# A new opening: half-gated second weight unit, norm gains on ScalarE, the third chunk of x in another place

**Trace summary.** How to read it: one execution, slowest core, us unless ns; L and a number is a source line. 1 busy time by engine, 2 the same in 40 slices (tenths; PEclk the granted TensorE clock), 3 DMA queues, 4 the chain that set the end, 5 groups by cost and what they waited for, 6 DMA issues and landing times.

```text
span 931.7 us, 13258 instructions; the slowest of 8 cores (924.0 to 931.7 us)
## 1 busy us (share of the span) xinstructions
PE 861.6 (92%) x4477; PEld 402.1 (43%) x4477; DVE 502.2 (54%) x785; ACT 307.6 (33%) x464; POOL 50.3 (5%) x89
## 2 busy tenths in 40 slices
PE   1469889999999999999999999999999999999993
PEld 0124334444444444444444444444444444445673
DVE  2744745666866665444854525356853233236856
ACT  3443566566422222222654211111133111111142
POOL 0320010000000000000000000000000000001001
PEclk9689989999999999999999999999999999999997
DMA  8974447646535326736046785333389983435304
GB/s 266 284 203 138 93 104 128 134 115 182 138 115 154 91 46 189 218 55 127 15 94 167 150 197 125 63 59 67 63 187 203 199 165 60 77 63 89 69 19 163
DMA packets 37137, 118.15 MB, mean 127 GB/s; under 512 B 3664, under 2 KB 15184, under 8 KB 31440
## 3 DMA queue, kind: packets, MB, share of 16 engines
q0 software_dynamic: 7776, 48.34, 30.0%
q1 hardware_dynamic: 28752, 68.43, 24.6%
q10 hardware_dynamic: 544, 0.52, 0.2%
HBM read 144.53 MB, written 12.58 MB: 169 GB/s over the span
## 4 chain that ended last, share of the span: by engine, by line
PE 79%; DMA 10%; DVE 5%; issue 3%; ACT 2%; SPq 1%; DVEq 0%; POOL 0%; ACTq 0%; POOLq 0%
PE ps L493 64%; PE ps L620 13%; DMA arena<-wada 4%; DMA outT<-arena 3%; PE ps L545 2%; DMA arena<-w 2%; DMA arena<-xc 1%; DVE arena L998 1%; DVE arena L1067 0%; SPq L1484 0%; DVE arena L1071 0%; DVE arena L1095 0%; DVE arena L1092 0%; ACT L722 0%; DVE arena L1323 0%
## 5 line engine op out<-in xcount | busy, mean ns | idle before, releaser
L493 PE MATMUL ps<-arena 128*128 128x512 bf16 (+1 forms) x3285 | 700.7, 376 | 52.0 <-DVE arena L980 16.4
L493 PEld LDWEIGHTS ps<-arena 128*128 128x128 bf16 x3285 | 321.9, 98 | 429.5 <-issue 68.0
L1169 DVE TENSOR_TENSOR arena<-ps,arena 128x512 bf16<-128x512 f32 x88 | 60.8, 691 | 152.0 <-PE ps L493 121.1
L866 ACT ACTIVATE arena<-ps 128x512 f32<-128x512 f32 x88 | 52.3, 596 | 202.5 <-PE ps L493 185.8
L620 PE MATMUL ps<-arena 128*128 128x512 bf16 (+1 forms) x616 | 116.9, 352 | 0.0
L620 PEld LDWEIGHTS ps<-arena 128*128 128x128 bf16 x616 | 60.3, 98 | 56.4
L891 ACT ACTIVATE arena<-arena 128x512 f32<-128x512 f32 (+2 forms) x40 | 21.8, 546 | 106.8 <-DVE arena L1246 93.5
L1130 DVE TENSOR_TENSOR arena<-ps,arena 128x512 f32<-128x512 f32 x32 | 22.1, 691 | 52.2 <-PE ps L493 50.2
L1398 POOL DMA_DIRECT2D arena<-w x33 | 17.6, 534 | 564.1 <-PE ps L493 463.0
L825 ACT ACTIVATE arena<-ps,arena 128x512 f32<-128x512 f32 x32 | 22.0, 688 | 58.7 <-PE ps L493 56.8
L830 ACT ACTIVATE arena<-ps,arena 128x512 f32<-128x512 f32 x32 | 22.0, 688 | 58.2 <-PE ps L493 58.2
(11 more groups left out here) (90 smaller groups left out, 500.5 us busy)
## 6 DMA issues: line engine op xcount, KB each, us to landing
arena<-w POOLq DMA_DIRECT2D x33, 1024.0 KB, 10.6
arena<-wada SPq DMA_DIRECT2D x40, 512.0 KB, 8.4
arena<-wd POOLq DMA_DIRECT2D x16, 704.0 KB, 7.5
arena<-arena SPq DMA_DIRECT2D x64, 130.0 KB, 2.9
arena<-xc SPq DMA_DIRECT2D x8, 1024.0 KB, 9.9
arena<-xc SPq DMA_DIRECT2D x4, 2048.0 KB, 23.9
outT<-arena SPq DMA_DIRECT2D x18, 256.0 KB, 10.3
arena<-wada SPq DMA_DIRECT2D x16, 256.0 KB, 9.7
```

The lines of the kernel that those rows point to most:

```text
L493: mm = e.matmul(out, lhsT=lt, rhs=rh, start=(i == 0), stop=(i == n - 1))
L866: e.activation(out=sg[i], in_=psum("gg", j, r), func=AF.Silu).then_inc(*sig_of("silu_g", ("sg", j, r), ("freed", "gg", j, r)))
L1169: e.tensor_tensor(out=ff(j, r), in0=psum("gv", j, r), in1=sg[i], op=ALU.mult).then_inc(*sig_of("ff_out", ("ff", j, r), ("freed", "gv", j, r)))
```

**Starting point.**

| | before |
|---|---|
| time, median of 3 runs (lowest to highest) | 932.48 us (932.41 to 935.34) |
| profiled execution: time / span of its slowest core | 933.38 us / 931.7 us |
| PE busy | 861.6 us (92%) |
| VectorE, ScalarE, GpSimd busy | 502.2, 307.6, 50.3 us |
| DMA, GB/s, in the first seven slices of 23.3 us | 266, 284, 203, 138, 93, 104, 128 |
| PE busy, in tenths, in those slices | 1, 4, 6, 9, 8, 8, 9 |
| granted TensorE clock, in tenths, in those slices | 9, 6, 8, 9, 9, 8, 9 |

**Computes.**

```python
c_act = silu(c)
sh1, sc1, gt1, sh2, sc2, gt2 = split(c_act @ w_ada + b_ada, 6)   # 6 x 1024
h = rmsnorm(x, norm1_g) * (1 + sc1) + sh1
conf_in, sc_in, gate_in = split(h @ w_in, [1024, 2560])
# mixer A: convolution module
ua, ub = split(conf_in + b_glu, 2)
u = ua * sigmoid(ub)                                  # 512 channels
u = silu(layernorm(causal_dwconv31(u) + dw_b))
y_a = u @ conf_w_out + conf_b_out
# mixer B: short gated convolution
g_b, g_c, v = split(sc_in, 3)
y_b = (g_b * causal_dwconv3(g_c * v)) @ sc_w_out
# merge, then a dense SwiGLU with its own norm, then a final norm
x = x + gt1 * ((sigmoid(gate_a) * y_a + sigmoid(gate_b) * y_b) @ w_o)
x = x + gt2 * swiglu(rmsnorm(x, norm2_g) * (1 + sc2) + sh2)
return rmsnorm(x, final_g)
```

**Patch.** The vector c arrives as one row of 4 KB; TensorE spreads it over the partitions by a matmul with a row of ones, and silu reads it from PSUM. The factor norm1_g goes into the dot product (as its scalar), and the two additions per channel group that finish gain and shift move from GpSimd to ScalarE. The second weight unit is loaded in two column halves, each in the layout of one pair of blocks, and u(2) waits for the first alone, u(3) for the second alone; both are issued when the scale half of the last pair of w_ada has landed. GpSimd then loads the third unit (slot E) when h of chunk 1 is done, and behind it chunk 2 of x into the place of the w_ada ring. Chunk 3 goes to the same place, loaded once h of chunk 2 is done. The squares of chunks 2 and 3 get a buffer of their own. The shifted copies and the convolution of chunk 0 move ahead of u of chunk 2, and sc(0, 2) ahead of u of chunk 3. The table of convolution taps is built in the opening.

```diff
-O_XST = (M + 16384, M + 32768, O_X, O_S)
+O_XST = (M + 16384, M + 32768, O_S, O_S)
+O_SQ1, O_CROW, O_ONE, O_GB = (O_C32, M + 49280), O_CSQ, O_MEAN, O_SQV2
...
     u(2, 0)
     u(3, 0)
+    s.append(("xsh", 0))
     u(2, 1)
-    s.append(("sq1", 2))
     u(3, 1)
-    sc(0, 0, [("st1", 2), ("h1", 2)])
-    sc(0, 1)
-    s.extend([("xsh", 0), ("stap",)])
+    sc(0, 0, [("sq1", 2)])
+    s.extend([("sc_g", 0, 1), ("st1", 2), ("sc_v", 0, 1), ("h1", 2, 0), ("sc_b", 0, 1)])
+    s.extend([("cv", j, 0) for j in range(4)])
+    s.extend([("h1", 2, 1), ("x3",)])
     u(0, 2)
+    u(1, 2)
     s.append(("sq1", 3))
-    for j in range(1, 4):
-        u(j, 2)
-    s.extend([("st1", 3), ("h1", 3)])
-    conv(0)
+    u(2, 2)
+    s.append(("st1", 3))
+    u(3, 2)
+    s.append(("h1", 3, 0))
+    sc(0, 2)
+    s.extend([("h1", 3, 1), ("xsh", 1)])
+    ln(0)
     for j in range(4):
         u(j, 3)
         step()
...
     flush()
-    sc(0, 2)
     sc(0, 3)
     conv(1)
...
# TensorE
+            def w8_half(s, blk, r):
+                c = (blk // 2) * 2048 + (blk % 2) * 128
+                return [(slot[s][:, c + kt * 256:c + kt * 256 + 128], hk(kt, r)) for kt in range(KD)]
...
+            def spread():
+                w.wait_ge(*at("one32"))
+                w.wait_ge(*at("cb"))
+                for h in range(2):
+                    group(take(h, ("cb", h)), [(one32[0:1, :], crow[0:1, h * 512:(h + 1) * 512])], ("cb", h))
...
             def u_unit(j, r):
                 s, blk = "AB"[j // 2], (j % 2) * 2
-                w.wait_ge(*at("w8h", j // 2, 0))
-                w.wait_ge(*at("w8h", j // 2, 1))
+                for q in range(2) if j < 2 else (j - 2,):
+                    w.wait_ge(*at("w8h", j // 2, q))
                 wait_h(r)
...
# ScalarE
+            def gains(k):
+                w.wait_ge(*at("gb1"))
+                w.wait_ge(*at("dot_sc", k))
+                e.activation(out=gm[:, k:k + 1], in_=mod[:, 8 + k:9 + k], func=AF.Identity, bias=gb1[:, k:k + 1]).then_inc(
+                    *sig_of("modul", ("gm1", k)))
+                w.wait_ge(*at("dot_sh", k))
+                e.activation(out=mod[:, k:k + 1], in_=mod[:, k:k + 1], func=AF.Identity, bias=vcol(C_BADA + k)).then_inc(
+                    *sig_of("modul", ("sh1", k)))
...
-                e.activation(out=cact, in_=cact, func=AF.Silu).then_inc(*sig_of("csilu", ("cact",)))
+                for h in range(2):
+                    w.wait_ge(*at("mm_cb", h))
+                    e.activation(out=cact[:, h * 512:(h + 1) * 512], in_=psum("cb", h), func=AF.Silu).then_inc(
+                        *sig_of("csilu", ("cact", h), ("freed", "cb", h)))
...
# VectorE, dot_pair and opening
-                e.scalar_tensor_tensor(out=junk[1], in0=wada[i][:, 1024:2048], scalar=1.0, in1=cact, op0=ALU.mult, op1=ALU.mult,
+                e.scalar_tensor_tensor(out=junk[1], in0=wada[i][:, 1024:2048], scalar=vcol(C_G1 + k), in1=cact, op0=ALU.mult, op1=ALU.mult,
                                        accum_out=mod[:, 8 + k:9 + k]).then_inc(*sig_of("dot", ("dot_sc", k)))
...
                 dot_pair(0)
+                build_stap()
...
# VectorE, the tiles of h of chunks 2 and 3
                 elif kind == "h1":
-                    for k in range(KD):
+                    for k in range(4 * a[1], 4 * a[1] + 4):
                         xhat(k, a[0])
                         if k in (2, 6):
                             h1_tile(k, a[0])
...
# GpSimd
             def half(i, q):
+                src = w_d["w8"][i]
...
+                else:
+                    src = src.rearrange("p (k c) -> p k c", c=512)[:, :, q * 256:(q + 1) * 256]
+                    dst = slot["B"][:, q * 2048:(q + 1) * 2048].rearrange("p (k c) -> p k c", c=256)
+                e.dma_start(out=dst, in_=src).then_inc(*landed("d_w%d%d" % (i, q), ("w8h", i, q)))
+
+            def load_x2(q):
+                h = 4 * TU
+                w.wait_ge(*at("dot_sh", 5))
+                e.dma_start(out=xst[2][:, q * h:(q + 1) * h], in_=xc_d[2][:, q * h:(q + 1) * h]).then_inc(
+                    *landed("d_x2%d" % q, ("x", 2, q)))
...
-                w.wait_ge(*at("vecs"))
-                for k in range(KD):
-                    gains(k)
-                    if k == KD - 2:
-                        w.wait_ge(*at("wada", KD - 2, 0))
-                        half(1, 0)
-                        half(1, 1)
-                w.wait_ge(*at("x", 2, 1))
+                w.wait_ge(*at("wada", KD - 1, 1))
+                half(1, 0)
+                half(1, 1)
                 for k in range(KD):
                     w.wait_ge(*at("h1", 1, k))
                 load("w8", 2, "E")
+                load_x2(0)
+                load_x2(1)
...
# SyncE
-                e.dma_start(out=cact, in_=cb_d).then_inc(*landed("d_cb", ("cb",)))
+                e.dma_start(out=crow[0:1, :], in_=cb_d[0:1, :]).then_inc(*landed("d_cb", ("cb",)))
...
-                w.wait_ge(*at("w8h", 1, 0))
-                load_x(2, 0)
-                load_x(2, 1)
-                w.wait_ge(*at("w8", 2))
-                w.wait_ge(*at("dot_sh", 5))
+
+            def load_x3():
+                for k in range(KD):
+                    w.wait_ge(*at("h1", 2, k))
                 load_x(3, 0)
                 load_x(3, 1)
```

More of the change, by code:

```diff
@@ L97, in u, with ln @@
         s.append(("u", j, r))
+    def ln(r):
+        pend.extend([("ln_a", r), ("ln_b", r)] + [("ln_s", j, r) for j in range(4)])
     def conv(r):
@@ L103, in conv @@
             s.append(("xsh", r + 1))
-        pend.extend([("ln_a", r), ("ln_b", r)] + [("ln_s", j, r) for j in range(4)])
+        ln(r)
     def sc(j, r, hook=()):
@@ L406, in emit @@
         xst = [f32ap(o, KD * TU) for o in O_XST]
-        sq1 = [bfap(O_C32 + i * 1024, TU) for i in range(8)]
+        sq1 = [[bfap(o + i * 1024, TU) for i in range(8)] for o in O_SQ1]
+        crow, one32, gb1 = f32ap(O_CROW, 1024), f32ap(O_ONE, 128), f32ap(O_GB, 8)
         cvp, gcs, acc = [f32ap(O_CVP + i * 8256, CW) for i in range(2)], ring32(O_GCS, 2), ring32(O_ACC, 2)
@@ L507, in st1 @@
                     w.wait_ge(*at("sq1", r, k))
-                group(out, [(ones_d, sq1[k]) for k in range(KD)], ("st1", r))
+                group(out, [(ones_d, sq1[r // 2][k]) for k in range(KD)], ("st1", r))
             def stream(k, r):
@@ L519, in stream @@
                         mm.then_inc(*done(key))
+            def spread():
[3 more added lines that the diff above has]
+                    group(take(h, ("cb", h)), [(one32[0:1, :], crow[0:1, h * 512:(h + 1) * 512])], ("cb", h))
             def opening():
+                spread()
                 st1(0, 7)
@@ L531, in u_unit @@
                 s, blk = "AB"[j // 2], (j % 2) * 2
-                w.wait_ge(*at("w8h", j // 2, 0))
-                w.wait_ge(*at("w8h", j // 2, 1))
+                for q in range(2) if j < 2 else (j - 2,):
+                    w.wait_ge(*at("w8h", j // 2, q))
                 wait_h(r)
-                group(next_bank(("ub", j, r)), w8(s, blk, r), ("ub", j, r))
-                group(next_bank(("ua", j, r)), w8(s, blk + 1, r), ("ua", j, r))
+                wt = (lambda b: w8(s, b, r)) if j < 2 else (lambda b: w8_half(s, b, r))
+                group(next_bank(("ub", j, r)), wt(blk), ("ub", j, r))
+                group(next_bank(("ua", j, r)), wt(blk + 1), ("ua", j, r))
             def conv(j, r):
@@ L713, in sq1_tile @@
                 if r > 0:
-                    w.wait_ge(*at("mm_st1", r - 1))
-                e.activation(out=sq1[k], in_=xstk(k, r), func=AF.Square).then_inc(*sig_of("square_a", ("sq1", r, k)))
+                    w.wait_ge(*(at("mm_st1", r - 1) if r != 2 else at("dot_sh", KD - 1)))
+                e.activation(out=sq1[r // 2][k], in_=xstk(k, r), func=AF.Square).then_inc(*sig_of("square_a", ("sq1", r, k)))
             def rstd1(r):
@@ L732, in h1_tile @@
                     *sig_of("h_act", ("h1", r, k)))
+            def gains(k):
[6 more added lines that the diff above has]
+                    *sig_of("modul", ("sh1", k)))
             def opening():
-                w.wait_ge(*at("cb"))
-                e.activation(out=cact, in_=cact, func=AF.Silu).then_inc(*sig_of("csilu", ("cact",)))
+                for h in range(2):
+                    w.wait_ge(*at("mm_cb", h))
+                    e.activation(out=cact[:, h * 512:(h + 1) * 512], in_=psum("cb", h), func=AF.Silu).then_inc(
+                        *sig_of("csilu", ("cact", h), ("freed", "cb", h)))
                 w.wait_ge(*at("vecs"))
@@ L745, in opening @@
                 for k in range(KD):
+                    gains(k)
                     h1_tile(k, 0)
@@ L762, in conv @@
                 if r == 0:
-                    w.wait_ge(*at("mm_st1", 3))
+                    w.wait_ge(*at("mm_st1", 1))
                 else:
@@ L787, in ln_s @@
             def ln_s(j, r):
+                if r == 0:
+                    for k in range(KD):
```

(40 more changed lines are left out.)

**Outcome.** Slower: a run takes 0.56% more time than it did.

| | before | after |
|---|---|---|
| time, median of 4 runs | 933.03 us | 938.59 us (937.46 to 938.85) |
| ratio after / before | | 1.0056, 95% interval [1.0040, 1.0073] |
| profiled execution: time / span of its slowest core | 933.38 / 931.7 us | 937.46 / 935.9 us |
| PE busy | 861.6 us | 863.6 us |
| VectorE, ScalarE, GpSimd busy | 502.2, 307.6, 50.3 us | 503.2, 311.4, 38.7 us |

The account below looks back on a forecast made before the run. TensorE was taken as busy throughout after about 130 us, so only its stops in the opening count: 2 + 4 + 1.5 + 1.9 less 3 less 2 is 4.4 us saved, giving 928 us, between 923.5 and 932.5.

Parts of the forecast that it names:

- the opening to save 9.4 us: TensorE's opening: 2 us earlier end, 4 us shorter second-unit stop, 1.5 us from the clock, 1.9 us third-unit wait.
- the new order to cost 5 us: Behind the opening: 3 us for the longer stop before u of chunk 2, 2 us for chunk 3's waits.
- 3 us of wait for chunk 3's squares: Before the statistics of chunk 3: its late load and squares make TensorE wait about 3 us.
- 2.5 us more for its h: After chunk 3's squares: another 2.5 us of TensorE wait.
- 2 us net of the old stop: Chunk 3: waits of about 3 and 2.5 us where 3.8 us stood, counted as 2 us lost.
- the split of h of chunk 2: Before u of chunk 2: VectorE empties the convolution's four results first, so the stop grows from 2.2 to about 5 us.
- the clock loss behind a stop: Matmuls behind stops (120 in 28.6 us, not 26.3): the loss moves rather than goes, counted at nothing.
- Its end: End of the opening's streamed matmuls, at 58.1 us before: expected 2 us earlier.
- The stop for the second weight unit: TensorE's 6.6 us stop after the streamed matmuls: expected 4 us shorter, by earlier issue and u(2) waiting for one half.
- The 1.5 us expected from the clock: The 64 matmuls behind the second-unit stop took 15.55 us, should take 14.0: a shorter stop gives back up to 1.5 us.
- the wait for the third unit: TensorE's 1.9 us wait in the opening: expected to go, as the load no longer stands behind chunk 2.
- The way to the other side: Strided halves land no sooner; both late chunks stop TensorE 6 us each at lowered clock: 936 us; slower had chance 0.14.

**Why the prediction was wrong.**

The prediction expected 928 us and the kernel took 938.6 us. It took the opening to save 9.4 us and the new order to cost 5 us; by the traces the one saved 4.8 us and the other cost 10.6 us.

**The main cause.** The change cuts h of chunks 2 and 3 into halves and puts the second half behind other work in VectorE's list. For chunk 3 that work is sc(0, 2), which VectorE and ScalarE pass to and fro. TensorE ran out of work at 125.7 us; VectorE was busy with that chain, or waiting in it, from 126.1 to 131.5 us, and only then took the four tiles that TensorE stood for. The stop was 10.4 us where it had been 3.8. With the second half moved ahead of sc(0, 2), and nothing else, the stop was 4.8 us and the kernel took 932.4 us: 6.2 us less than with the change, which is all that it had lost. The same move for chunk 2, ahead of the end of sc(0, 1) and the convolution's four results, took a stop of 6.2 us to 0.4 us and the kernel to 932.4 us as well. With both it took 926.4 us, 0.83% less than the kernel before ([0.64%, 1.01%]).

**The step that failed: what precedes h of chunk 3.** The prediction counted 3 us of wait for chunk 3's squares, as its load would be late, and 2.5 us more for its h: 2 us net of the old stop. In the trace of the change the squares made TensorE wait for nothing, and h made it stand 10.4 us: net, this stop cost 6.5 us and not 2. The prediction saw the split of h of chunk 2, with VectorE emptying the convolution between the halves, and sized that stop about right (5 us expected, 6.2 measured). It put the same split of chunk 3, further on in the list and around sc(0, 2), at nothing. In both splits VectorE was 5.5 us on what stands between the halves (92.5 to 97.9 us, and 126.0 to 131.5 us), in part waiting for ScalarE, and with the halves together the two stops were 5.9 and 5.6 us shorter.

It also let the clock loss behind a stop move but not grow. After the change there is one slow stretch more: the 96 matmuls behind the stop of 6.2 us took 22.9 us, where 48 at the full clock took 10.52, so 1.8 us were lost. Small gaps that the change did away with, 1.8 us in all before and 0.6 us after, make up for most of that.

**Chunk 3 was not late where it was thought to be.** With the change its two halves landed 6.6 us (the median) after their issue at 102.3 us, and the squares began at 110.7 us when the list came to them, without a wait. The late load is a second limit, hidden under the first: with h of chunks 2 and 3 each in one piece TensorE stood 1.8 us for it, and 3.0 us with h of chunk 2 alone in one piece, where VectorE stood 2.9 us for the second half of chunk 3.

**The opening's saving was half of what was expected, term by term.** Its end moved by 1.0 us (58.1 to 57.1), not by 2. The stop for the second weight unit fell from 6.6 to 4.1 us, 2.5 and not 4: the first column half was issued at 51.7 us and used at 61.2 us, so most of the wait is the load itself. Before, TensorE went on 11.3 us after the issue, with both halves, and the first half had landed after 7.7 us; so waiting for one half alone gave 1.8 us where loads like the old ones would have given 3.6. The 1.5 us expected from the clock were not given back. The granted clock was still 0.73 from 61.3 to 70 us, behind the shorter stop, and the 120 matmuls of this stretch took 28.4 us, against 27.8 us before. Only the wait for the third unit went as counted, 1.9 us. So the 4.8 us are 1.0 + 2.5 + 1.9 less 0.6. With an order close to that of before put back behind the new opening the kernel took 928.6 us, 4.4 us less than before. That is near to 4.8 us in part by luck: this run had a stop of 3.0 us of its own, for the squares of chunk 2, and won its time back in shorter stops later.

**The way to the other side was named, with the wrong reason.** As the strongest way to be wrong the prediction gave 936 us, for two stops of 6 us at a lowered clock, and laid them on late chunks. The stops came, 6.2 and 10.4 us, and the time came near (938.6 us); but what made the stops was the order, as the two moves show, so the nearness of the time is luck.

The Trainium skill, page "Perfetto Trace Analysis", section "Tensor Engine Instruction (MATMUL, LD_WEIGHTS)", states that ACT, DVE and GpSimd (ScalarE, VectorE and GpSimd) are strict FIFO: each runs its instructions in the order in which they stand in its queue. The trace agrees: VectorE stood idle for 1.5 and 0.9 us within the chain of sc(0, 2), until 127.5 and 129.1 us, while the next four tiles of h, which waited for nothing but their turn, stayed behind it; with the halves together VectorE scaled them straight after the first four.

**What to carry to other kernels.**

When a piece of work that the bottleneck waits for is cut in two, list what each engine has in its order between the two parts, and add it to the stop in full, with its waits on other engines: here four tiles of 0.6 to 0.7 us each came 5.5 us late. Put the work that feeds TensorE ahead of work that only drains it. And measure a new order and a new load schedule apart: this opening gained 4.8 us in its trace, and an order behind it that lost 10.6 us hid that.

**What the runs showed of the hardware.**

- Finer rows, with other loads beside them: the two column halves of the second weight unit, cut from rows of the weight eight times finer than the old halves' (512 bytes and 4 KB per partition, by their shapes), took 10.9 us (median) from issue to landing, against 9.1 us for the two halves of the same unit before, and the first was used 9.5 us after its issue, against a landing after 7.7 us (`53.40 7.71 DMA arena<-w` in the chain of waits before). GpSimd issued three more loads right behind them, from 55.4 us on, and no run shows how much of the difference is the rows'. The Trainium skill, page "DMA: Bandwidth & Descriptors", section "Specifications", gives 512 bytes as the least transfer for line rate; no run here shows these rows apart from the other loads, so none bears this out or speaks against it.
- Loads issued close together share: the third weight unit landed 16.2 us after its issue with the two halves of chunk 2 issued right behind it and the second weight unit still on its way, and 8.5 us after its issue before, when no other large load was on its way. The halves of chunk 2 took 20.7 us, the halves of chunk 3 6.6 us; these came from SyncE and those from GpSimd, so the issuing engine differs as well. With the change TensorE did not wait for any of them.
- The clock behind a stop: behind stops of 1.8, 1.9 and 2.2 us the matmuls ran at the full clock (granted clock 1.00; 48 in 10.52 us twice, and 56 in 12.25 us). Behind stops of 2.95 us and 3.0 us the granted clock was 0.72 and 0.70 in the mean of the first 5 to 6 us: 120 took 27.75 us, where 26.3 would be the full clock, and 48 took 12.14 us, not 10.52. The loss did not grow with the stop from there: 96 matmuls, 21.0 us at the full clock, took 22.4 us behind 4.8 us, 23.5 us behind 5.8 us and 23.2 us behind 10.4 us.
